# A third pair of value blocks as seven products, two weight sums on GpSimd, and the causal mask moved

**Profiler page.** The page is one execution under the profiler, slowest core; times in us unless marked ns, Lnnn a source line. Parts: engine busy times, 40 slices in busy tenths (PEclk is TensorE's granted clock), DMA queues, the critical chain, the costliest instruction groups (busy, mean ns, idle before and its releaser), DMA issues.

```text
span 698.3 us, 9946 instructions
## 1 busy us (share of the span) xinstructions
PE 688.9 (99%) x3696; PEld 587.2 (84%) x3696; DVE 559.9 (80%) x834; ACT 405.1 (58%) x540; POOL 84.6 (12%) x70
## 2 busy tenths in 40 slices
PE   9999999999999999999999999999999999999995
PEld 8888888888888788888888888888888888888885
DVE  6788788999787776877778999976897738898757
ACT  6866555556377546755555556487546725576451
POOL 0022204000000000022104000000004372140001
PEclk9999999999999999999999999999999999999999
DMA  9966653356685053755453357664356274443001
GB/s 338 363 237 232 219 201 121 121 181 236 239 336 213 1 207 153 259 187 189 180 189 128 114 179 292 245 239 183 122 213 262 73 294 133 174 158 138 1 1 60
DMA packets 21253, 129.34 MB, mean 185 GB/s; under 512 B 2520, under 2 KB 3936, under 8 KB 7008
## 3 DMA queue, kind: packets, MB, share of 16 engines
q1 hardware_dynamic: 19872, 127.51, 50.0%
q10 hardware_dynamic: 1344, 1.34, 0.6%
HBM read 127.79 MB, written 1.06 MB: 185 GB/s over the span
## 4 chain that ended last, share of the span: by engine, by line
PE 89%; DVE 7%; DMA 1%; ACT 1%; issue 1%; ACTq 0%; DVEq 0%
PE ps L550 25%; PE ps L515 13%; PE ps L556 13%; PE ps L517 13%; PE ps L516 13%; DVE wlo L1763 3%; PE ps L535 1%; PE ps L709 1%; PE ps L813 1%; DMA raw<-in_win 1%; ACT whi L1296 1%; PE ps L569 1%; PE ps L1219 1%; PE ps L539 1%; DVE raw L397 1%
## 5 line engine op out<-in xcount | busy, mean ns | idle before, releaser
L1296 ACT ACTIVATE whi<-raw 128x2048 fp32r<-128x2048 f32 (+1 forms) x90 | 167.5, 1864 | 60.5 <-PE ps L517 41.7
L1763 DVE TENSOR_TENSOR wlo<-raw,whi 128x2048 fp32r<-128x2048 f32 (+1 forms) x83 | 184.5, 2242 | 17.9 <-ACT whi L1296 17.7
L550 PE MATMUL ps<-xt,whi 128*128 128x512 f32 x752 | 180.4, 391 | 0.1
L550 PEld LDWEIGHTS ps<-xt,whi 128*128 128x128 f32 x752 | 138.0, 188 | 27.1 <-issue 0.5
L515 PE MATMUL ps<-whi,xt 128*128 128x512 f32 (+2 forms) x330 | 130.8, 396 | 0.0
L517 PE MATMUL ps<-whi,xt 128*128 128x512 f32 (+2 forms) x330 | 126.2, 382 | 0.0
L516 PE MATMUL ps<-wlo,xt 128*128 128x512 f32 (+2 forms) x330 | 126.0, 382 | 0.0
L556 PEld LDWEIGHTS ps<-xt,wlo 128*128 128x128 f32 x752 | 96.4, 191 | 3.7
L556 PE MATMUL ps<-xt,wlo 128*128 128x256 f32 x752 | 97.5, 283 | 0.0
L1857 DVE TENSOR_TENSOR wlo<-raw,whi 128x2048 fp32r<-128x2048 f32 x32 | 73.2, 2289 | 0.9
L515 PEld LDWEIGHTS ps<-whi,xt 128*128 128x128 f32 x330 | 62.1, 188 | 13.7 <-issue 2.4
(11 more groups left out here) (278 smaller groups left out, 870.8 us busy)
## 6 DMA issues: line engine op xcount, KB each, us to landing
raw<-in_gu SPq DMA_DIRECT2D x41, 1024.0 KB, 4.8
raw<-in_dn SPq DMA_DIRECT2D x22, 1024.0 KB, 4.8
raw<-in_win SPq DMA_DIRECT2D x8, 1024.0 KB, 6.5
raw<-in_fqk SPq DMA_DIRECT2D x8, 1024.0 KB, 4.8
raw<-in_wout SPq DMA_DIRECT2D x4, 1024.0 KB, 4.8
raw<-in_fg SPq DMA_DIRECT2D x4, 1024.0 KB, 5.6
raw<-in_fv SPq DMA_DIRECT2D x4, 1024.0 KB, 6.1
raw<-in_fo SPq DMA_DIRECT2D x4, 1024.0 KB, 4.7
```

The costliest lines, as they stand in the source:

```text
L550: return pe.matmul(ps[:, banks[u], :], wh[:, k * S + u * P:k * S + (u + 1) * P], x, start=k == 0, stop=k == KD - 1)
L1296: act.activation(whi[:, c % RING, w], raw[:, c % RING, w], ACT.Copy).then_inc(hi_ready, 1)
L1763: dve.tensor_tensor(wlo[:, c % RING, w], raw[:, c % RING, w], whi[:, c % RING, w].bitcast(F32), ALU.subtract).then_inc(lo_ready, 1)
```

**Starting point.**

| what | value |
|---|---|
| time, median of 3 | 699.87 us |
| the profiled execution: time, span | 700.12 us, 698.3 us |
| busy: TensorE, VectorE, ScalarE, GpSimd | 688.9, 559.9, 405.1, 84.6 us |
| granted TensorE clock, whole span | 0.998 |
| chain that ended last: PE, DVE, DMA, ACT | 89%, 7%, 1%, 1% of the span |
| TensorE busy from 492 to 520 us (heads 3 to 7 of queries and keys) | 27.91 of 28.00 us |
| TensorE busy from 531 to 554 us (end of the values, attention) | 22.45 of 23.00 us |
| ScalarE, exponentials of the first head | 540.18 to 541.07 us |
| TensorE, turning of the first head's probabilities | from 542.42 us |

**Task.**

```python
def _fox_mixer(x, w_in, b_f, w_out):
    ...
    q, k, v, f_logit, gate = _split(x @ w_in, [H * dh, H * dh, H * dh, H, D])
    ...
    log_f = jax.nn.log_sigmoid((f_logit + b_f).astype(jnp.float32))
    cum = jnp.cumsum(log_f, axis=1)
    ...
        s = jnp.einsum('bqhd,bshd->bhqs', q_b, k).astype(jnp.float32) * scale
        s = s + jnp.transpose(c_b, (0, 2, 1))[..., None] - cum_t[:, :, None, :]
        s = jnp.where(kpos[None, :] <= qpos[:, None], s, -jnp.inf)
        p = jax.nn.softmax(s, axis=-1).astype(v.dtype)
        return jnp.einsum('bhqs,bshd->bqhd', p, v)
    ...
    return (jax.nn.silu(gate) * o.reshape(B, S, D)) @ w_out
```

**Patch.** A third pair of the values becomes seven products (`V7` from 2 to 3), so one pair is left with eight. The weight sums of the first two pairs are made by GpSimd and those of the third by VectorE in the eighth head, where before VectorE made both in the fifth and sixth. The causal mask is added into the bias in VectorE's fourth head of the query and key steps instead of between the value chunks, and the copies that spread the cumulated gates start in heads 1 and 2 instead of 5 and 7. ScalarE rounds the weights before the input sums instead of after. The second half of the values is finished for its first tokens before the loop over heads and for the others in its second step, each released by its own signal.

```diff
@@ -61,7 +61,7 @@
 SLOTS = ND + NS
 
 
-V7 = 2
+V7 = 3
 V_SLOTS = KD // 2 + V7
 
 
@@ -1034,8 +1034,9 @@
                         for k in range(2):
                             w = slice(k * D + nb * BANK, k * D + (nb + 1) * BANK)
                             m = three(ps[:, v_bank(t, nb), :], *v_given(p, k, t), wh[:, w], wl[:, w], p == V7 and k == 0 and t == nb == 1, p == KD // 2 - 1 and k == 1)
+                        if between and t != nb:
+                            m.then_inc(v_left, 1)
                     if nb == 0 and between:
-                        m.then_inc(v_left, 1)
                         between()
                 m.then_inc(chunk_used, 1)
 
@@ -1524,21 +1525,21 @@
             act.activation(fe, fe, ACT.Ln, bias=1.0).then_inc(f_soft, 1)
             load_table(ACT.Exp)
             for h in range(H2):
-                if h == 4:
-                    act.wait_ge(cum_ready, 1)
-                    act.dma_start(cum_rows, ncum).then_inc(cum_spread, 16)
-                if h == 6:
-                    act.wait_ge(cum_spread, 16)
-                    act.dma_start(bias2[:, :, P:3 * P], cum_rows.partition_broadcast(P)).then_inc(cum_spread, 16)
                 act.wait_ge(chunk_used, C_FQK + h + 1)
                 if h >= 2:
                     act.wait_ge(qk2_ready, 3 * (h - 1))
                 bank = 4 + 2 * (h % 2)
                 act.activation(qk_sum[:, h % 2, :, :], ps[:, bank:bank + 2, S:2 * S], ACT.Copy).then_inc(cross_copied, 1)
+                hi(C_FQK + h + RING)
                 if 1 <= h <= V7:
                     act.wait_ge(s_sum, 8 * NS + 5 * h)
                     act.activation(hth[:, h - 1, :], v_sums[:, h - 1, :], ACT.Copy).then_inc(ss_hi, 1)
-                hi(C_FQK + h + RING)
+                if h == 0:
+                    act.wait_ge(cum_ready, 1)
+                    act.dma_start(cum_rows, ncum).then_inc(cum_spread, 16)
+                if h == 1:
+                    act.wait_ge(cum_spread, 16)
+                    act.dma_start(bias2[:, :, P:3 * P], cum_rows.partition_broadcast(P)).then_inc(cum_spread, 16)
             for c in range(C_FQK + H2 + RING, C_FO + 1):
                 hi(c)
             act.wait_ge(chunk_used, C_FV + 2 * V7)
@@ -1715,6 +1716,8 @@
 
             sums(0)
             sums(1)
+            for j in range(V7 - 1):
+                weight_sums(pool, C_FV + 2 * j)
             for c in range(C_FO, C_DQ):
                 lo(c)
 
@@ -2115,6 +2118,14 @@
             dve.tensor_tensor(fl, fe, fm, ALU.subtract).then_inc(f_log, 1)
             dve.wait_ge(f_log, 1)
             dve.tensor_tensor_scan(ncum, fl, fl, zero[0:H2, :], ALU.add, ALU.bypass).then_inc(cum_ready, 1)
+            def causal_bias():
+
+                dve.wait_ge(cst_landed, 16)
+                dve.wait_ge(cum_spread, 32)
+                diagonal_mask = mask[:, P:2 * P].unsqueeze(1).broadcast_to([P, H2, P])
+                for to, of in ((0, P), (2 * P, 2 * P)):
+                    dve.tensor_tensor(bias2[:, :, to:to + P], bias2[:, :, of:of + P], diagonal_mask, ALU.add).then_inc(f_order, 1)
+
             def v_input_sums(j):
 
                 k = slice(2 * j, 2 * j + 2)
@@ -2143,16 +2154,15 @@
                 dve.wait_ge(qk2_ready, 3 * h + 1)
                 dve.scalar_tensor_tensor(out=q2t[:, h, :], in0=qk_sum[:, h % 2, 0, :], scalar=SCALE2, in1=rstd_row, op0=ALU.mult, op1=ALU.mult).then_inc(qk2_ready, 1)
                 dve.tensor_tensor(k2t[:, h, :], qk_sum[:, h % 2, 1, :], rstd_row, ALU.mult).then_inc(qk2_ready, 1)
-                if h == 4:
-                    weight_sums(dve, C_FV)
                 lo(C_FQK + h + RING)
                 if h < V7:
                     v_input_sums(h)
                 if 1 <= h <= V7:
                     v_sums_lo(h - 1)
-                for j in range(1, V7):
-                    if h == 3 + 2 * j:
-                        weight_sums(dve, C_FV + 2 * j)
+                if h == 3:
+                    causal_bias()
+                if h == 3 + 2 * (V7 - 1):
+                    weight_sums(dve, C_FV + 2 * (V7 - 1))
 
             def v_shared():
 
@@ -2168,11 +2178,11 @@
 
             def values_out(nb, tokens=range(NT)):
 
-                if nb:
-                    dve.wait_ge(chunk_used, C_FV + V_SLOTS)
-                else:
-                    dve.wait_ge(v_left, 1)
                 for t in tokens:
+                    if nb == t == 1:
+                        dve.wait_ge(chunk_used, C_FV + V_SLOTS)
+                    else:
+                        dve.wait_ge(v_left, 1 + nb)
                     dve.wait_ge(v_act, 2 * nb + t + 1)
                     v = v2[:, t, nb * BANK:(nb + 1) * BANK]
                     dve.scalar_tensor_tensor(out=v, in0=ps[:, v_bank(t, nb), :], scalar=rstd[:, t:t + 1], in1=v, op0=ALU.mult, op1=ALU.add).then_inc(v_dve, 1)
@@ -2181,18 +2191,14 @@
                 masked(1, h, lambda t: bias2[:, h, 0:P] if t == 0 else bias2[:, h, P:3 * P], fox_scores(h))
 
             lo(C_FQK + H2 + RING)
-            dve.wait_ge(cst_landed, 16)
-            dve.wait_ge(cum_spread, 32)
-            diagonal_mask = mask[:, P:2 * P].unsqueeze(1).broadcast_to([P, H2, P])
-            for to, of in ((0, P), (2 * P, 2 * P)):
-                dve.tensor_tensor(bias2[:, :, to:to + P], bias2[:, :, of:of + P], diagonal_mask, ALU.add).then_inc(f_order, 1)
-            dve.wait_ge(f_order, 6)
             for c in range(C_FQK + H2 + RING + 1, C_FO):
                 lo(c)
             v_shared()
             values_out(0)
+            dve.wait_ge(f_order, 6)
             causal(0)
             causal(1)
+            values_out(1, [0])
 
             def gated(i, h, gate, done):
 
@@ -2211,8 +2217,8 @@
                 probs_out(1, h - 1, fox_turned(h - 1))
                 if h == 1:
                     causal(2)
-                if 2 <= h <= 3:
-                    values_out(1, [h - 2])
+                if h == 2:
+                    values_out(1, [1])
                 if h == 7:
                     attn_lo(2, [4], 0)
                     attn_lo(3, [5], 2)
```

**After the run.** Run time went up by 1.2%.

The change made the kernel slower: 708.71 us (median of 4 runs, 707.63 to 709.80) against 699.82 us before, a ratio of 1.0124 with a 95% interval of 1.0110 to 1.0137. The profiled execution has a span of 705.8 us against 698.3 us.

A forecast was written before the change was run, and what follows sets the result against it. TensorE was taken to bound the changed stage; -1.56 + 0.5 + 0.9 us was called a gain of 0.2 to 0.4 us, giving 699.4 us, range 698.3 to 700.3 with 8 chances in 10.

The forecast's parts named there:

- two stalls saved: TensorE's 0.33 us stall for head 2's sum and its 0.55 us wait at 549.14 should both go.
- about 1.4 us of new waiting: TensorE waits about 0.5 us more for head 4's sum and 0.9 us more for the first exponentials.
- -1.56 + 0.5 + 0.9: Matmuls and stalls removed, 1.56 us; added waits for head 4's sum, 0.5, and the first exponentials, 0.9.
- GpSimd's weight sums are wanted some ten microseconds after their data are there and cost nothing.: Query and key steps: weight sums moved to GpSimd have about ten microseconds of slack, so they add no time.
- The forecast's own way to be slower: VectorE slips another microsecond under the mask, late ScalarE rounding delays the head loop: 701.0 us; over 0.2% slower had 0.07.
- Three matmuls saved, 0.68 us: Value products: three fewer matmuls on TensorE, 0.227 us apart, save 0.68 us.
- The stall for head 2's sum would go: Query and key heads: TensorE's 0.33 us stall goes, as VectorE comes there about a microsecond sooner.
- The mask makes head 4's sum late by 0.5 us: Mask's 2.36 us behind VectorE's fourth head: sum ends near 509.4, TensorE wants it at 508.9.
- ScalarE's rounding of the second output chunk ahead of the exponentials, 0.9 us: Before the first exponentials: rounding moves from 536.32 to 539.8, so TensorE waits 0.9 us more.
- The 0.55 us stall inside the head loop would go: Wait at 549.14 after VectorE finished value tokens: one such step leaves the loop, so 0.55 us goes.

**Why the prediction was wrong.**

The forecast was 699.4 us, at most 700.3, from three matmuls and two stalls saved against about 1.4 us of new waiting. Measured were 708.7 us. A time over 0.2% slower had been given 7 chances in 100. The terms that the forecast adds up, -1.56 + 0.5 + 0.9, come to a gain of 0.16 us, not of 0.2 to 0.4.

**Main cause.** The weight sums that the change moved to GpSimd (all operands in SBUF) and VectorE's instructions with two SBUF inputs held each other up: where they met, one ended before the other made progress. In the traced execution a 128 x 128 addition of VectorE that takes 0.29 us alone took 2.37 us and ended 0.15 us after GpSimd's 2.71 us sum. TensorE can start a head of queries and keys only when VectorE has added up the head two before it. VectorE lost 4.2 us ahead of head 2's sum and another 3.3 us in the mask's two additions ahead of head 4's, and TensorE waited 3.07 and 2.73 us. In the four microseconds behind the first wait its granted clock was 0.57, and the eighteen matmuls there took 1.6 us longer than usual (3.97 us from the first start to the next group, where such a stretch takes 2.36). The query and key steps grew by 7.47 us. With zero fills in place of GpSimd's sums, which only write, the kernel took 700.84 us and that stretch had its old length to 0.01 us; with GpSimd's sums alone put into the kernel before, it took 705.38 us against 699.66.

**The step that failed: "GpSimd's weight sums are wanted some ten microseconds after their data are there and cost nothing."** The first half is right as far as the trace shows: no engine is seen waiting for their results. The second does not follow: it asked only when the sums are needed, not what they do to VectorE, which paces the next head. The term put at nothing was worth 5.7 us alone in the kernel before, and 7.9 us in the whole change by the run with zero fills. The forecast's own way to be slower, VectorE late for a sum, named the right chain, but put one more microsecond there, for the mask, and 701.0 us.

The trace of the kernel before held the sign. In the feed-forward stages GpSimd's 128 x 128 additions come in fours, of which the first takes about 2.5 us and the others mostly 0.46 us:

```profile
301.59 2.59 POOL L1704 TENSOR_TENSOR XN<-work 128x128 f32<-128x128 f32 x1 [182.18 <-DVE work L1815]
304.14 0.46 POOL L1705 TENSOR_TENSOR XN<-work 128x128 f32<-128x128 f32 x1
```

```profile
301.57 2.29 DVE L1857 TENSOR_TENSOR wlo<-raw,whi 128x2048 fp32r<-128x2048 f32 x1
```

The long one starts 0.02 us after VectorE's, which has two SBUF inputs, and ends 0.32 us after it. That fits a wait for it.

The Trainium skill has the rule in "SBUF — State Buffer", section "Who interferes with whom": "A DVE instruction with two SBUF inputs contends with a GpSimd instruction that reads SBUF, not with one that only writes it". The traces agree: 2.37 us instead of 0.29 beside GpSimd's sum, 0.29 us unchanged beside GpSimd's fills. An addition with one of its inputs from PSUM stayed at 0.68 us beside a GpSimd sum. In the section "SBUF: two separate sides" the same page of the Trainium skill calls the pair of ports that the two engines share "an exclusive lock", held for a whole instruction, and not a sharing of bandwidth; VectorE's held-up additions ended 0.14 to 0.16 us after GpSimd's sums, which agrees.

**Three matmuls saved, 0.68 us: right but reduced.** From the first value product to the first scores it is 17.69 us before and 17.44 after, 0.25 less. The other 0.4 us went to a short wait for the low parts of the third pair's weight sums, which VectorE makes in its last head; a gap in the matmuls of the third pair shows it (538.50 to 539.01, where 0.23 is usual), and the matmuls right behind the gap are a little further apart.

**The stall for head 2's sum would go: right only without GpSimd's sums.** With zero fills in their place VectorE reached head 2's sum at 495.64 and TensorE did not wait; in the change as made it became 3.07 us.

**The mask makes head 4's sum late by 0.5 us: right in kind.** With VectorE making all weight sums, or GpSimd only writing, sixteen matmuls there took 4.14 and 4.15 instead of 3.82 us, 0.33 us. With GpSimd's second set beside it the mask took 5.63 instead of 2.36 us, and TensorE waited 2.73.

**ScalarE's rounding of the second output chunk ahead of the exponentials, 0.9 us: right.** After the change the rounding runs right up to the first exponential:

```profile
546.81 1.91 ACT L1297 ACTIVATE whi<-raw 128x2048 fp32r<-128x2048 f32 x1
548.62 0.38 ACT L1423 ACTIVATE work<-work,st 128x128 f32<-128x128 f32 x1
```

TensorE's wait before it turns the first head's probabilities is 0.89 us in the change, with VectorE making all weight sums, and with GpSimd only writing.

**The 0.55 us stall inside the head loop would go: wrong.** A stall of 0.72 us stands two heads earlier instead. VectorE's finishing of value tokens still stands in that loop once; that it makes this stall is argued from the order of VectorE's list, no run took it out.

Without the collision the remaining terms are, from the traced execution with zero fills against that of before, -0.24 (value products), +1.04 (from the first scores to the first probabilities) and +0.18 (head loop), together about +1 us; measured were 700.84 against 699.66 us, ratio 1.0015. So without the collision the kernel would still not have been faster. The forecast had this rest at -0.16 us by its terms, and it is about +1 us, mostly because the 0.55 us stall moved instead of going and the saved matmuls gave only a quarter of a microsecond. No run isolates the third pair, ScalarE's new order or the new signals, so this rest is told by the traces alone.

The mask's new place was a large part of the loss only beside GpSimd's sums (without them it cost 0.33 us), and taking it back did not help: put back alone, with all else of the change, the kernel took 708.84 us. That saved 2.98 us in the query and key steps and cost 3.47 us among the value products, since there the mask stood before weights that the third pair now needs.

**What to carry to other kernels.**

Before work is moved from VectorE to GpSimd, look at which VectorE instructions will run beside it and where their inputs lie: here those with both in SBUF waited for a whole GpSimd instruction (2.37 instead of 0.29 us), and short ones suffered most for their length. Free time on GpSimd and slack in its own deadlines say nothing about this. GpSimd's sums can still fit beside VectorE instructions that read PSUM (0.68 us, unchanged), or where VectorE has slack behind it, as at the second set when the sums were moved alone. A mismatch between equal GpSimd instructions in a trace (2.59 against 0.46 us) is a sign that they already collide.

**What was not expected of the hardware.**

VectorE's 128 x 128 additions became up to 8 times as long (2.37 against 0.29 us) beside one GpSimd instruction of 2.71 us, while a GpSimd fill of 2048 elements per partition at the same place had no effect. An idle time of TensorE of 3.07 us was followed by 4 us at a granted 0.57, and so was one of 1.99 us at another place, in the kernel with the mask put back. One of 2.73 us was not: sixteen matmuls right after it took their usual 2.07 us, and the window behind it shows the full clock (busy time and count of TensorE, its weight loads, VectorE, ScalarE and GpSimd, then the granted clock, 1.00):

```profile
515.90:520.00 4.10, 4.05 (x25) 3.71 (x26) 4.07 (x7) 0.00 (x0) 0.44 (x1) 1.00 0.15 16
```

So the length of a wait alone did not decide here whether the clock fell; what did is open.
